# Nine score tiles whose sums ScalarE places in PSUM and takes back, in units 4 to 6

## What was changed

In units 4, 5 and 6 the tiles at places 2, 4 and 6 of JB_ORDER (896, 768 and 640 columns) are no longer added by VectorE. ScalarE copies the running sum from SBUF into the tile's PSUM area ("p") once tile i-2 is taken, PE's products add to it (start is false), and ScalarE copies the area back to SBUF ("t"). Places of "p" and "t" are put into UNIT_WORK. VectorE's multiplication by the norms stands at the "t" place for these tiles, and the bias is added earlier: ahead of the wait for the products, for tile 2 already in unit 5, for tiles 4 and 6 after the adds of tiles 1 and 3 of unit 6. The waits elsewhere only count anew (wait_taken).

```diff
@@ -61,8 +61,12 @@
 
 
 JB_ORDER = (7, 0, 6, 1, 5, 2, 4, 3)
-UNIT_WORK = (("s", 0), ("g", 0), ("b", 0), ("q", 0), ("s", 1), ("s", 2), ("e", 0), ("g", 1), ("b", 1), ("h", 0), ("q", 1), ("v", 0), ("l", 0), ("g", 2), ("e", 1), ("s", 3), ("g", 3), ("s", 4),
-             ("g", 4), ("b", 2), ("q", 2), ("c", 0), ("h", 1), ("g", 5), ("e", 2), ("s", 5), ("l", 1), ("g", 6), ("b", 3), ("s", 6), ("g", 7), ("q", 3), ("v", 1), ("g", 8), ("s", 7), ("c", 1), ("g", 9))
+SUMMED_BY_ACT = (4, 5, 6)
+TILES_OF_ACT = (2, 4, 6)
+UNIT_WORK = (("s", 0), ("g", 0), ("b", 0), ("q", 0), ("s", 1), ("p", 2), ("s", 2), ("e", 0), ("g", 1), ("b", 1), ("h", 0), ("q", 1), ("v", 0), ("t", 2), ("l", 0), ("g", 2), ("p", 4), ("e", 1), ("s", 3), ("g", 3), ("s", 4),
+             ("g", 4), ("b", 2), ("q", 2), ("c", 0), ("t", 4), ("h", 1), ("g", 5), ("p", 6), ("e", 2), ("s", 5), ("l", 1), ("g", 6), ("b", 3), ("s", 6), ("g", 7), ("q", 3), ("v", 1), ("g", 8), ("t", 6), ("s", 7), ("c", 1), ("g", 9))
+RESCALED = (("x", 0), ("x", 1), ("x", 2), ("b", 2), ("x", 3), ("x", 4), ("x", 5), ("x", 6), ("x", 7),
+            ("b", 0), ("b", 1), ("b", 4), ("b", 3), ("b", 6), ("b", 5), ("b", 7))
 BIASED_IN = ((0, 1, 2, 3), (4, 5), (6, 7))
 EXP_IN = ((0, 1), (2, 3, 4), (5, 6, 7))
 INVERTED_IN = ((), (0, 1), (2, 3))
@@ -106,6 +110,26 @@
 def tile_before(jb):
 
     return LAST0 - 8 + JB_ORDER.index(jb)
+
+
+def summed_by_act(i):
+
+    return i // 8 in SUMMED_BY_ACT and i % 8 in TILES_OF_ACT
+
+
+def nth_by_act(i):
+
+    return sum(summed_by_act(k) for k in range(i + 1))
+
+
+def nth_by_dve(i):
+
+    return sum(not summed_by_act(k) for k in range(8, i + 1))
+
+
+def nth_rescaled(kind, j):
+
+    return RESCALED.index((kind, j)) + 1
 
 
 def map_slope(m):
@@ -284,7 +308,7 @@
 
     qt_ps, qt_hi_ready, qt_lo_ready = sem("qt_ps"), sem("qt_hi_ready"), sem("qt_lo_ready")
     h_scaled, h_hi_ready, h_lo_ready = sem("h_scaled"), sem("h_hi_ready"), sem("h_lo_ready")
-    sc_ps, sc_copied, sc_taken, sc_rescaled = sem("sc_ps"), sem("sc_copied"), sem("sc_taken"), sem("sc_rescaled")
+    sc_set, sc_by_act, sc_ps, sc_copied, sc_taken, sc_rescaled = sem("sc_set"), sem("sc_by_act"), sem("sc_ps"), sem("sc_copied"), sem("sc_taken"), sem("sc_rescaled")
     wg_hi_ready, wg_lo_ready, g_step, gate_copied, silu_ready = sem("wg_hi_ready"), sem("wg_lo_ready"), sem("g_step"), sem("gate_copied"), sem("silu_ready")
     p_ready, inv_ready, mixer_ready = sem("p_ready"), sem("inv_ready"), sem("mixer_ready")
     aT_ps, aT_hi_ready, aT_lo_ready = sem("aT_ps"), sem("aT_hi_ready"), sem("aT_lo_ready")
@@ -414,7 +438,7 @@
     def in_unit(u):
 
         for kind, i in UNIT_WORK:
-            if kind == "s":
+            if kind == "s" or kind in "pt" and u in SUMMED_BY_ACT:
                 yield kind, 8 * u + i
             elif kind == "q" and u + 1 < UNITS:
                 yield kind, 4 * (u + 1) + i
@@ -426,6 +450,15 @@
                 work = {"b": BIASED_IN, "e": EXP_IN, "v": INVERTED_IN, "c": COMBINED_IN}[kind]
                 if u < len(work) and i < len(work[u]):
                     yield kind, work[u][i]
+
+    def wait_taken(engine, i):
+
+        if i < 8:
+            engine.wait_ge(sc_copied, i + 1)
+        elif summed_by_act(i):
+            engine.wait_ge(sc_by_act, nth_by_act(i))
+        else:
+            engine.wait_ge(sc_taken, nth_by_dve(i))
 
     with es, nc.Block() as block:
 
@@ -702,6 +735,21 @@
                 width = P * (JB_ORDER[i] + 1)
                 nc.scalar.activation(tile_sc(JB_ORDER[i]), tile_ps(i, width), ACT.Copy).then_inc(sc_copied, 1)
 
+            def set_scores(i):
+
+                u, j = divmod(i, 8)
+                wait_taken(act, i - 2)
+                wait_taken(act, i - 8)
+                if u == RAW_UNITS:
+                    act.wait_ge(sc_rescaled, nth_rescaled("b", j))
+                jb = JB_ORDER[j]
+                nc.scalar.activation(tile_ps(i, P * (jb + 1)), tile_sc(jb), ACT.Copy).then_inc(sc_set, 1)
+
+            def take_scores(i):
+                act.wait_ge(sc_ps, i + 1)
+                jb = JB_ORDER[i % 8]
+                nc.scalar.activation(tile_sc(jb), tile_ps(i, P * (jb + 1)), ACT.Copy).then_inc(sc_by_act, 1)
+
             def split_wg_hi(e):
                 act.wait_ge(wg_loaded[e % WG_SLOTS], 16 * (e // WG_SLOTS + 1))
                 if e < WG_SPLITS:
@@ -729,7 +777,7 @@
                 if d == 0:
 
                     act.wait_ge(h_scaled, KT - RAW_K)
-                    act.wait_ge(sc_taken, 8 * (UNITS - 2))
+                    wait_taken(act, LAST0 - 1)
                 elif d == 1:
 
                     act.wait_ge(g_step, G_STEPS)
@@ -763,7 +811,7 @@
                 at0 = score_offset(jb)
                 tile = sc[:, at0:at0 + P * (jb + 1)]
 
-                act.wait_ge(sc_taken, LAST0 + place - 7)
+                wait_taken(act, LAST0 + place)
                 nc.scalar.activation(tile, tile, ACT.Exp, scale=-1.0, bias=neg_max[:, 0, jb:jb + 1], accum_out=row_sum[:, 0, jb:jb + 1]).then_inc(p_ready, 1)
 
             def take_mixed_hi(jb):
@@ -865,6 +913,10 @@
                         follow_gate(n)
                     elif kind == "s" and u == 0:
                         copy_scores(n)
+                    elif kind == "p":
+                        set_scores(n)
+                    elif kind == "t":
+                        take_scores(n)
                     elif kind == "e":
                         exp_map(n)
                     elif kind == "v":
@@ -1056,33 +1108,35 @@
                 jb = JB_ORDER[j]
                 width = P * (jb + 1)
                 tile, ps = tile_sc(jb), tile_ps(i, width)
-                if u == 0:
+                if u == 0 or summed_by_act(i):
                     return
+                if u == RAW_UNITS:
+                    bias_scores(j)
+                    dve.wait_ge(sc_rescaled, nth_rescaled("b", j))
+                else:
+                    wait_taken(dve, i - 8)
                 dve.wait_ge(sc_ps, i + 1)
-                if u == 1:
-                    dve.wait_ge(sc_copied, i - 7)
-                elif u == RAW_UNITS:
-                    bias_scores(j)
-                    dve.wait_ge(sc_rescaled, 8 + j + 1)
-                else:
-                    dve.wait_ge(sc_taken, i - 15)
                 nc.vector.tensor_tensor(tile, ps, tile, ALU.add).then_inc(sc_taken, 1)
                 if u == RAW_UNITS - 1:
                     scale_scores(j)
+                if u == RAW_UNITS and j + 3 in (4, 6):
+                    bias_scores(j + 3)
 
             def scale_scores(j):
 
                 if j == 0:
                     dve.wait_ge(rstd_row_ready, 2)
-                dve.wait_ge(sc_taken, 8 * (RAW_UNITS - 2) + j + 1)
+                wait_taken(dve, 8 * (RAW_UNITS - 1) + j)
                 tile = flat_sc(JB_ORDER[j])
                 nc.vector.tensor_tensor(tile, tile, rstd_row[:, 0:tile.shape[-1]], ALU.mult).then_inc(sc_rescaled, 1)
+                if j == 2:
+                    bias_scores(j)
 
             def bias_scores(j):
 
-                if j == 0:
+                if j == 2:
                     dve.wait_ge(alibi_loaded, 16)
-                dve.wait_ge(sc_rescaled, 8 + j)
+                dve.wait_ge(sc_rescaled, nth_rescaled("x", j))
                 tile = flat_sc(JB_ORDER[j])
                 nc.vector.tensor_tensor(tile, tile, alibi[:, S - tile.shape[-1]:S], ALU.add).then_inc(sc_rescaled, 1)
 
@@ -1091,7 +1145,7 @@
                 jb = LAST[place]
                 tile = tile_sc(jb)
                 dve.wait_ge(sc_ps, LAST0 + place + 1)
-                dve.wait_ge(sc_taken, tile_before(jb) - 7)
+                wait_taken(dve, tile_before(jb))
                 nc.vector.tensor_tensor_reduce(out=tile, in0=tile_ps(LAST0 + place, P * (jb + 1)), in1=tile, scale=-1.0, scalar=3.0e38, op0=ALU.add, op1=ALU.min,
                                                accum_out=neg_max[:, 0, jb:jb + 1]).then_inc(sc_taken, 1)
 
@@ -1237,6 +1291,8 @@
                 for kind, n in in_unit(u):
                     if kind == "s":
                         add_scores(n)
+                    elif kind == "t" and u == RAW_UNITS - 1:
+                        scale_scores(n % 8)
                     elif kind == "q":
                         take_qt_lo(n)
                     elif kind == "l":
@@ -1484,10 +1540,10 @@
                 u = i // 8
                 if i == 0:
                     pe.wait_ge(d_taken, MAPS)
-                elif 2 <= i < 10:
-                    pe.wait_ge(sc_copied, i - 1)
-                elif i >= 10:
-                    pe.wait_ge(sc_taken, i - 9)
+                elif summed_by_act(i):
+                    pe.wait_ge(sc_set, nth_by_act(i))
+                elif i >= 2:
+                    wait_taken(pe, i - 2)
                 for kk in range(2):
 
                     pe.wait_ge(qt_lo_ready, 4 * u + 2 * (kk + 1))
@@ -1496,7 +1552,7 @@
                         for n, c0, c1 in chunks_of(P * (jb + 1)):
```

(6 more changed lines are left out.)

## The program it belongs to

```python
h = rmsnorm(x, norm_g[i]) * (1.0 + scale) + shift
u = h @ w_in
q, k, v, gate = jnp.split(u, [2 * H * dk, 4 * H * dk, 4 * H * dk + DA_WIDTH], axis=-1)
...
    s = jnp.einsum('bhmqd,bhmkd->bhmqk', qb, k).astype(jnp.float32)
    dist = (q_pos[:, None] - key_pos[None, :]).astype(jnp.float32)
    s = s - slopes[None, :, None, None, None] * dist
    s = jnp.where(dist >= 0, s, -jnp.inf)
    p = jax.nn.softmax(s, axis=-1)
    attn = p[:, :, 0] - lam * p[:, :, 1]
```

## The kernel as it stood

| what | value |
|---|---|
| time of three runs | 679.05, 680.2, 739.77 us (median 680.2) |
| the profiled execution | 680.23 us; span of its slowest core 678.4 us |
| PE, DVE, ACT busy over the span | 95%, 81%, 59% |
| stretch 364 to 388 us: PE, DVE, ACT busy of 24.00 | 24.00, 20.99, 9.84 us |
| stretch 388 to 412 us: PE, DVE, ACT busy of 24.00 | 18.87, 23.60, 9.04 us |
| stretch 412 to 437 us: PE, DVE, ACT busy of 25.00 | 22.91, 21.46, 8.34 us |
| ACT's waits for the DMA of wg_raw, 364 to 437 us | 10.3 us, 5 times, longest 3.6 us |
| granted clock of TensorE | 1.00 in all three stretches |

### Its profile

The page is one execution under the profiler, slowest core; times in us unless marked ns, Lnnn a source line. Parts: engine busy times, 40 slices in busy tenths (PEclk is TensorE's granted clock), DMA queues, the critical chain, the costliest instruction groups (busy, mean ns, idle before and its releaser), DMA issues.

```text
span 678.4 us, 8989 instructions; the slowest of 8 cores (672.1 to 678.4 us)
## 1 busy us (share of the span) xinstructions
PE 642.4 (95%) x3344; PEld 543.8 (80%) x3344; DVE 547.9 (81%) x651; ACT 397.4 (59%) x585; POOL 78.5 (12%) x68
## 2 busy tenths in 40 slices
PE   5999999999999999999999898899999999999993
PEld 2877778788877667888899787788999999997882
DVE  3888998999997787588878898875578987787985
ACT  3444445344556644656643442368997788878852
POOL 1332213920000000000001310000000000022000
PEclk9999999999999999999999999999999999999997
DMA  7999997999869562767566562537959999938992
GB/s 237 329 329 336 326 338 254 287 335 330 266 205 296 181 203 85 244 200 224 124 211 175 169 179 69 179 148 231 326 202 294 333 327 334 326 140 257 322 344 69
DMA packets 41229, 165.62 MB, mean 244 GB/s; under 512 B 4961, under 2 KB 5089, under 8 KB 30561
## 3 DMA queue, kind: packets, MB, share of 16 engines
q1 hardware_dynamic: 41042, 164.79, 75.2%
q10 hardware_dynamic: 144, 0.26, 0.1%
HBM read 163.98 MB, written 1.05 MB: 243 GB/s over the span
## 4 chain that ended last, share of the span: by engine, by line
PE 50%; DVE 24%; DMA 16%; ACT 4%; issue 4%; SPq 1%; POOL 0%; DVEq 0%; POOLq 0%; ACTq 0%
PE psA L1563 15%; DMA ada<-ada_T 8%; PE psA L1498 8%; PE psB L1631 7%; PE psA L1435 4%; DVE ada L1129 4%; PE psA L1417 4%; PE psB L1417 4%; PE psB L1526 3%; DMA wg_raw<-w_g 3%; DMA final_row<-final_in 3%; DMA wkd_raw<-w_kd 2%; DVE wg_lo L963 2%; DVE hT_lo L979 2%; DVE hT_lo L972 2%
## 5 line engine op out<-in xcount | busy, mean ns | idle before, releaser
L711 ACT ACTIVATE wg_hi<-wg_raw 128x512 fp32r<-128x512 f32 x64 | 39.6, 627 | 76.9 <-PE psB L1526 54.5
L1129 DVE SCALAR_TENSOR_TENSOR ada<-ada,c_row 128x2048 f32<-128x2048 f32 x32 | 73.4, 2293 | 11.9 <-ACT c_row L782 7.0
L1563 PE MATMUL psA<-attn_T_lo,x_cols_hi 128*128 128x512 f32 x192 | 66.3, 345 | 0.0
L1563 PE MATMUL psA<-attn_T_hi,x_cols_lo 128*128 128x512 f32 x192 | 66.2, 345 | 0.0
L1563 PE MATMUL psA<-attn_T_hi,x_cols_hi 128*128 128x512 f32 x192 | 65.6, 342 | 0.3 <-DVE attn_T_lo L963 0.3
L1498 PE MATMUL psA<-hT_hi,q_tilde_hi 128*128 128x384 f32 (+5 forms) x192 | 57.5, 353 | 8.6 <-DVE scores L1069 8.3
L652 ACT ACTIVATE wkd_hi<-wkd_raw 128x512 fp32r<-128x512 f32 x32 | 20.2, 632 | 76.5 <-PE psB L1417 51.8
L963 DVE TENSOR_TENSOR wg_lo<-wg_raw,wg_hi 128x512 fp32r<-128x512 f32 x64 | 50.8, 796 | 17.1 <-ACT wg_hi L711 16.8
L1498 PE MATMUL psA<-hT_lo,q_tilde_hi 128*128 128x384 f32 (+5 forms) x192 | 55.1, 341 | 0.0
L1498 PE MATMUL psA<-hT_hi,q_tilde_lo 128*128 128x384 f32 (+5 forms) x192 | 55.0, 341 | 0.0
L1417 PE MATMUL psA<-hT_hi,wkd_hi 128*128 128x512 f32 x128 | 41.0, 402 | 8.2 <-DVE hT_lo L979 8.2
(11 more groups left out here) (190 smaller groups left out, 1678.3 us busy)
## 6 DMA issues: line engine op xcount, KB each, us to landing
ada<-ada_T SPq DMA_DIRECT2D x32, 1024.0 KB, 13.0
wv_raw<-w_vo SPq DMA_DIRECT2D x32, 1024.0 KB, 9.5
wq_raw<-w_q SPq DMA_DIRECT2D x32, 512.0 KB, 6.0
wg_raw<-w_g SPq DMA_DIRECT2D x64, 256.0 KB, 3.7
ada_gate<-ada_T SPq DMA_DIRECT2D x16, 1024.0 KB, 8.3
xT<-x_T SPq DMA_DIRECT2D x16, 512.0 KB, 15.7
wkd_raw<-w_kd SPq DMA_DIRECT2D x32, 256.0 KB, 11.1
wk<-w_k SPq DMA_DIRECT2D x16, 512.0 KB, 7.2
```

Source lines behind the costliest of these rows:

```text
L711: nc.scalar.activation(wg[e % WG_SPLITS][0][:], wg_raw[e % WG_SLOTS][:], ACT.Copy).then_inc(wg_hi_ready, 1)
L1129: nc.vector.scalar_tensor_tensor(out=ada[n % 4][:], in0=ada[n % 4][:], scalar=1.0, in1=c_row[:], op0=ALU.mult, op1=ALU.mult, accum_out=mod ...
L1563: last = nc.tensor.matmul(psA[:, to + P * jb0:to + P * (4 * half + 4)], xc[d % 2][a][:, kt, :], aT[b][:, attn_row(4 * half, kt), jb0 % 4:4 ...
```

## On the chip

Run time went up by 0.85%.

The changed kernel took 687.48 us (median) against 680.58 us for the kernel before on the same chips: ratio 1.0085, 95% interval 1.0045 to 1.0126. It is slower by about 6 us, within 2%. The profiled execution has a span of 685.6 us on its slowest core (core 0); before it was 678.4 us (core 6). Core 0 itself went from 677.3 to 685.6 us.

The account below looks back on a forecast made before the run. PE was taken to bound units 4 to 6: 13.5 us of new waits for fills against at most 7.2 us regained, about 6 us slower less some overlap, gave 685 us, range 675 to 693 us.

Parts of the forecast that it names:

- both terms of its sum: Units 4 to 6: 13.5 us of new PE waits for fills, against at most 7.2 us regained from VectorE's adds.
- Tile 2 waits 1.0, tile 4 1.9, tile 6 1.6 us: Units 4 to 6: new PE waits for ScalarE's fills ahead of these tiles, about 4.5 us a unit.
- Freeing VectorE should free most of those 7.2 us: Units 4 to 6: nine adds, about 8.6 us, leave VectorE, freeing most of PE's 7.2 us of waits.
- 13.5 us against at most 7.2 us, about 6 us slower: Units 4 to 6: new waits for fills against PE's regained waits for VectorE's adds, net slower, less some overlap.
- The way to the other side: Units 4 to 6: ScalarE reaches fills earlier as VectorE releases weight slots sooner; most of 7.2 us returns, 675 us.

## Afterwards

### Why the prediction was right

The prediction said 685 us, slower but within 2%, for one reason: PE would wait for ScalarE's fills longer than it had waited for VectorE's adds. The measured time is 687.48 us, ratio 1.0085 (1.0045 to 1.0126). The mechanism of the loss was right; both terms of its sum had the wrong size.

A fill is ScalarE's copy of the running sum from SBUF into the PSUM area of a tile, ahead of the tile's products; a take is its copy back behind them. Tiles 2, 4 and 6 are the three of each unit that ScalarE now sums, in units 4 to 6.

**The main cause: a fill in PSUM now stands between one tile and the next, and ScalarE reaches it late.** With the change, PE waited 11.0 to 11.9 us in nine waits for nine fills; before, 5.4 to 7.2 us in five waits for VectorE's adds. With the fills alone taken out, the kernel took 678.73 us against 680.72 us, ratio 0.9978, so the fills are worth about 7 us of 680. With fills and takes of the same length only placed sooner in ScalarE's order, the waits for fills fell to 4.1 to 4.9 us and the ratio to 1.0055. So some 60% of these waits came from the place, and the rest from a fill that follows a late add. In time the place is worth less: 2 us by the ratios, whose intervals overlap, 3 us by the span averaged over the cores. Some 3 us of new waits for adds and for a gate split took the place of those that went, and the 12 products behind the longest wait took 4.1 to 4.9 us on seven cores and not 2.7. The granted clock does not explain the loss of the change: a core that has 1.00 in both kernels from 364 to 470 us lost 7.0 us, with waits of 11.9 us against 6.1.

**"Tile 2 waits 1.0, tile 4 1.9, tile 6 1.6 us" was the right mechanism, mis-sized.** Measured in units 4 and 6: 0.88, 1.34 and 1.09 us, 3.3 us a unit and not 4.5. Part is arithmetic: the prediction's own terms give 0.9 us for tile 2 (0.59 + 1.0 less 0.7) and 1.7 to 1.8 us for tile 4 (372.5 or 372.6 less 370.8). The copies were close to their estimates (0.92, 0.81 and 0.70 us for 896, 768 and 640 columns, against 1.0, 0.9 and 0.75), but those estimates and each operation ahead were added end to end, while in the trace successive starts on ScalarE lie about 0.1 us closer than the lengths say: take 2 starts at 370.25 us and lasts 0.91, and the gate split behind it starts at 371.05. Unit 5 cost more than the others, 1.54, 1.34 and 1.69 us, and another 1.0 us of waiting for a take ahead of it.

**"Freeing VectorE should free most of those 7.2 us" failed.** With VectorE relieved and no fill in the way, PE still waited 2.6 to 3.3 us for VectorE's adds and up to 1.3 us for a take, and the time fell by 2 us only. Two of the five waits of before, 1.5 us and 1.2 to 1.7 us, were for adds that went to ScalarE, and they are gone. The longest, for the add of tile 0 in unit 5, fell from 1.9 to 2.8 us down to 0.6 to 1.4 us. But that for the add of tile 5 in unit 5 grew from 0.2 to 0.8 us up to 1.3 to 1.7 us, and a short one, for tile 0 in unit 6, went from 0.4 to 0.6 us; each of these three adds stays with VectorE, behind other work in its order. Late gate weights are a small part: with an eighth of each weight load moved in the kernel before, the longest wait went from 1.9 to 2.8 us down to 1.7 to 2.1 us on the eight cores, the others hardly changed, and the ratio was 0.9982. How much of these waits is VectorE's amount of work, and how much its delay by GpSimd (last section), no run shows. In the changed kernel no wait for an add is listed, since the fill that follows comes last and takes the whole wait on its name.

**"13.5 us against at most 7.2 us, about 6 us slower" came out by luck.** Priced by the kernel without fills, the fills cost about 7 us where 13.5 was said, and the relief of VectorE gave back 1.5 us by the ratio, 2 by the medians, where up to 7.2 was said (and part of that may be the granted clock, which without fills was 1.00 on all eight cores from 388 to 412 us and 0.93 on four of them before). The cost was put some 6 us too high and the relief some 5 us, and the two errors cancelled. The measured change is 5.8 us by the ratio, 6.9 by the medians.

**The earlier bias**, on which the prediction put no price, is worth nothing: alone it gave a ratio of 0.9997 (0.9986 to 1.0008).

**The way to the other side**, that ScalarE would reach the fills sooner because weight slots come free sooner, did not happen. ScalarE's waits for the weights' DMA did fall, from 4.6 to 10.3 us on the eight cores (364 to 437 us) to 2.2 to 4.5 us (364 to 445 us); with the fills left out they were 3.9 to 8.6 us, so most of that fall comes with the fills and not with VectorE's relief. Take and fill wait for their own place in the order, behind gate splits that wait for PE's gate steps.

### What to carry to other kernels

Before work is moved from a loaded engine to an idle one, ask where it lands between producer and consumer: an operation that had followed the products (the add) became one that must precede them (the fill), and an engine with 40% idle time was still too late for all nine. When a helper engine enters the path, place its part right behind what releases it and let deferrable work wait, but check what that work feeds: two roundings of the next hidden states, put off on ScalarE until behind the fills, cut one wait from 1.34 to 0.61 us and came back as a late weight load and a wait of up to 2.86 us where 1.09 had been (686.78 us, ratio 1.0077). And price the relief by a run that leaves the new cost out; here it was 2 us, so an ordering of the fills that hid every one of them could hardly have won more than that.

### What the runs showed of the hardware

- VectorE's subtraction for a gate split takes 0.68 us, but 2.68 us while GpSimd multiplies two tiles of SBUF; core 6 of the kernel before, start and length, and the same again ahead of its longest wait for an add (2.83 us, until 390.90 us):

```profile
377.13 2.68 DVE L963 TENSOR_TENSOR wg_lo<-wg_raw,wg_hi 128x512 fp32r<-128x512 f32 x1
...
388.09 1.62 DVE L963 TENSOR_TENSOR wg_lo<-wg_raw,wg_hi 128x512 fp32r<-128x512 f32 x1 [1.69 <-ACT wg_hi L711]
```

```profile
375.81 3.45 POOL L1349 TENSOR_TENSOR x_keys<-x_keys,rstd_row 128x1024 f32<-128x1024 f32 x1 [10.06 <-DMA x_keys<-x_T]
...
386.81 2.35 POOL L1349 TENSOR_TENSOR x_keys<-x_keys,rstd_row 128x1024 f32<-128x1024 f32 x1 [7.55 <-DMA x_keys<-x_T]
```

  Two microseconds of VectorE's lateness can come from such an overlap. In the kernel before, each of the eight cores has one in the last 6 us before its longest wait ends: a subtraction of 1.62 to 2.80 us, or a combination of two maps of 3.18 to 3.40 us that takes 1.27 us alone. How much of the waits for adds this makes up was not tried. The Trainium skill's page "GPSIMD Engine Reference", section Specifications, says that GpSimd's SBUF interfaces are shared with VectorE and that instructions with two SBUF inputs contend; this subtraction has two, and the rows agree.
- VectorE and ScalarE kept their program order in the chains read here: with the roundings put off, a fill stayed behind a gate split that waited for a DMA of 4.99 us, with ScalarE idle. The Trainium skill's page "Perfetto Trace Analysis", section Tensor Engine Instruction, calls both strict FIFO; the chains agree.
- ScalarE's copy into PSUM and its copy out of PSUM cost the same, 918 and 909 ns for 896 columns.
- A granted clock of 0.83 over 24 us went with one wait of 3.97 us (ScalarE summing in units 5 and 6 only); 12 products that take 2.69 us at 1.00 took 4.79 us behind it.
